# Weight buffers of the expert stages loaded within the mixers, the two up matrices loaded apart, and the second expert's rows turned between the first expert's up matmuls

**Profile.** One profiled execution on the slowest core, in us unless ns is written; L12 is line 12 of the kernel. 1 busy time (PEld: TensorE's weight loads), 2 busy tenths in 40 slices (PEclk: granted clock), 3 DMA queues, 4 the chain that ended last, 5 costly groups with the idle time before them and its releaser, 6 DMA issues.

```text
span 1376.6 us, 30415 instructions
## 1 busy us (share of the span) xinstructions
PE 1218.3 (89%) x13325; PEld 772.6 (56%) x13325; DVE 470.5 (34%) x1160; ACT 280.3 (20%) x709; POOL 153.5 (11%) x211
## 2 busy tenths in 40 slices
PE   6987999958999999859998899998886999999981
PEld 4443445547777777635444444444546777777760
DVE  5668543251000000214355752336734000000024
ACT  2122342110000000012345531224310000000003
POOL 1211120010000000110112321111001000000101
PEclk9999999968999999989999999899976999999996
DMA  9200130069999999962001400121118999999954
GB/s 310 19 6 2 35 152 31 16 237 356 358 398 397 392 396 414 404 230 107 23 8 38 166 12 20 46 77 65 47 51 287 384 361 407 391 394 405 413 235 153
DMA packets 73427, 283.73 MB, mean 206 GB/s; under 512 B 20205, under 2 KB 21277, under 8 KB 65098
## 3 DMA queue, kind: packets, MB, share of 16 engines
q1 hardware_dynamic: 56190, 237.94, 44.9%
q0 software_dynamic: 9216, 31.11, 6.4%
q10 hardware_dynamic: 7884, 12.65, 2.7%
HBM read 257.20 MB, written 24.48 MB: 205 GB/s over the span
## 4 chain that ended last, share of the span: by engine, by line
PE 59%; DMA 12%; issue 8%; DVE 7%; POOL 2%; ACT 1%; SPq 0%; POOLq 0%; ACTq 0%; DVEq 0%
PE bank L1162 21%; DMA slot<-in_moe_w 11%; PE bank L864 9%; PE bank L1178 8%; PE bank L1088 6%; PE bank L1021 2%; PE bank L988 2%; PE bank L1147 2%; PE bank L997 2%; POOL slot L2150 1%; PE bank L1059 1%; PE bank L887 1%; DMA arena<-normed_rows,arena 1%; DMA arena<-expert_rows,arena 1%; PE bank L1099 1%
## 5 line engine op out<-in xcount | busy, mean ns | idle before, releaser
L1162 PE MATMUL bank<-arena,slot 128*64 128x96 f32 x8192 | 358.5, 250 | 19.1 <-DMA slot<-in_moe_w 12.5
L1162 PEld LDWEIGHTS bank<-arena,slot 128*64 128x64 f32 x8192 | 349.7, 139 | 27.0 <-DMA slot<-in_moe_w 15.1
L864 PE MATMUL bank<-slot,xT 128*128 128x512 f32 x512 | 237.2, 619 | 3.1 <-DVE stats L1710 2.0
L864 PEld LDWEIGHTS bank<-slot,xT 128*128 128x128 f32 x512 | 99.6, 199 | 121.6 <-issue 117.6
L1971 DVE TENSOR_TENSOR arena<-arena,bank 128x384 f32<-128x384 f32 x32 | 17.7, 554 | 396.3 <-PE bank L1178 198.2
L1178 PE MATMUL bank<-slot,arena 128*32 128x512 f32 x1056 | 138.7, 600 | 0.7 <-issue 0.7
L1088 PE MATMUL bank<-slot,normed 128*128 128x512 f32 x208 | 96.5, 616 | 3.6 <-issue 1.3
L1459 ACT ACTIVATE arena<-bank 128x384 f32<-128x384 f32 x32 | 15.7, 491 | 404.1 <-PE bank L1162 404.1
L1178 PEld LDWEIGHTS bank<-slot,arena 128*32 128x32 f32 x1056 | 38.2, 111 | 68.5 <-issue 64.4
L2188 POOL DMA_INDIRECT arena<-normed_rows,arena x32 | 29.3, 916 | 409.0 <-PE bank L1147 374.3
L1178 PE MATMUL bank<-xT,arena 128*32 128x512 f32 x480 | 71.6, 594 | 0.0
(11 more groups left out here) (191 smaller groups left out, 1143.5 us busy)
## 6 DMA issues: line engine op xcount, KB each, us to landing
slot<-in_moe_w SPq DMA_DIRECT2D x86, 2048.0 KB, 17.9
xT<-in_moe_w SPq DMA_DIRECT2D x10, 2048.0 KB, 23.8
slot<-in_w_in_odd SPq DMA_DIRECT2D x6, 2048.0 KB, 14.3
slot<-in_w_in_even SPq DMA_DIRECT2D x3, 2048.0 KB, 12.9
expert_rows<-arena ACTq DMA_DIRECT2D x32, 192.0 KB, 10.5
slot<-in_w_out_even SPq DMA_DIRECT2D x2, 2048.0 KB, 11.7
normed_rows<-slot POOLq DMA_DIRECT2D x8, 512.0 KB, 2.9
expert_rows<-arena ACTq DMA_DIRECT2D x32, 128.0 KB, 8.4
```

What stands on the lines that cost most here:

```text
L864: last = nc.tensor.matmul(b[o:o + wide, 0:n], xT[:, k, P * t + o:P * t + o + wide], w[:, k, 0:n], start=(k == 0), stop=(k == KC - 1))
L1162: last = nc.tensor.matmul(bank[o:o + 64, b, CAP * m:CAP * m + CAP], weights(w[par])[:, k, at_:at_ + 64], xgT[:, par, k, :], start=(k == 0) ...
```

**Timings so far.**

| | us |
|---|---|
| median of 3 runs | 1378.71 (1373.52 to 1379.34) |
| the profiled execution | 1378.68 |
| its span in the profile | 1376.6 |
| TensorE busy (PE) | 1218.3 (89%) |
| up matmuls L1162, both layers | 358.5 |
| down matmuls L1178, both layers | 138.7 + 71.6 |
| turning L1147, both layers | 37.8 |

**Task.**

```python
def hier_moe(x, w_group, b_group, w_expert, b_expert, w1, w3, w2):
    ...  # gate: top-1 of 4 groups, then top-2 of the 4 experts in it
    y = jnp.zeros_like(x)
    for e in range(MOE_EXPERTS):           # 16
        hid = jax.nn.silu(x @ w1[e]) * (x @ w3[e])   # 1024 -> 512
        y = y + gate[:, e:e + 1] * (hid @ w2[e])     # 512 -> 1024
    return y
...
for l in range(DEPTH):                     # 2
    ...
    h_p = h_p + y                          # mixer
    ...                                    # h += hier_moe(rmsnorm(h)), both groups of rows together
```

**Modification.** It renumbers the buffers, moves the normalised rows and the router's scratch out of slot 1 and the arena's end to other places of the arena, issues five to six loads of the first two experts before the lists are known (each as soon as its buffer is left), gives w1 and w3 semaphores of their own, so that w1 is reloaded after the first half of the up matmuls, and turns the second expert's rows between the first expert's w1 and w3 matmuls.

```diff
-SB_K, SB_V, SB_Q = 1, 2, 0
-DF_K, DF_V, DF_Q = 4, 1, 2
-OUT_EVEN, OUT_ODD = (0, 4), (0, 4)
-W1, W3, W2 = (1, 3), (2, 5), (4, 0)
+SB_K, SB_V, SB_Q = 1, 4, 0
+DF_K, DF_V, DF_Q = 2, 1, 4
+OUT_EVEN, OUT_ODD = (0, 2), (0, 2)
+W1, W3, W2 = (1, 3), (4, 5), (2, 0)
...
-        xn_of = [(slot[:, 1, 0:3 * DM] if n in (1, 3) else lo[:, 1024:4096]).rearrange("p (r d) -> p r d", r=3)
-                 for n in range(5)]
-        junk_of = [slot[:, 1, 3 * DM:4 * DM] if n in (1, 3) else hi[:, 0:DM] for n in range(5)]
+        XN_AT = (8832, 7808, 9856)
...
         def xn(n, t):
-            return xn_of[n][:, t % 3, :]
+            if n in (1, 3):
+                return arena[:, XN_AT[t % 3]:XN_AT[t % 3] + DM]
+            return lo[:, DM * (1 + t % 3):DM * (2 + t % 3)]
+        def junk(n, t):
+            return xn(n, t) if n in (1, 3) else hi[:, 0:DM]
+        def xn_free(eng, n, t):
+            eng.wait_ge(bank_filled, number[("xT", n, t - 3, 1)] + 1)
+            if n in (1, 3):
+                eng.wait_ge(x_stored[n // 2][t % 3], 16 * (t // 3))
...
+            w3_load(0, 0, 0)
+            w_out_load(w_out_even, OUT_EVEN, (lambda: sp.wait_ge(bank_filled, number[("u", 3)] + 1),
+                                              lambda: None))
             def experts(l, first, then=()):
-                first(W3[0])
-                w_load(moe_w3, W3[0], l, 0, 0)
+                first(W1[0])
+                w1_load(l, 0, 0)
+                if l > 0:
+                    first(W3[0])
+                    w3_load(l, 0, 0)
+                first(W1[1])
+                w1_load(l, 1, 1)
+                first(W3[1])
+                w3_load(l, 1, 1)
                 w2_load(l, 0, 0, first)
-                first(W1[0])
-                w_load(moe_w1, W1[0], l, 0, 0)
-                first(W3[1])
-                w_load(moe_w3, W3[1], l, 1, 1)
+                w2_load(l, 1, 1, first)
                 full = crowded(sp, l)
...
                 with sp.Else():
-                    first(W1[1])
                     sp.wait_ge(xg_turned[l], 1)
-                    w_load(moe_w1, W1[1], l, 1, 1)
-                    w2_load(l, 1, 1, first)
                     w2_ring_load(l, 2)
                     for e in range(NE):
                         if e + 2 < NE:
+                            sp.wait_ge(half_done[l], e + 1)
+                            w1_load(l, ORDER[e + 2], e % 2)
                             sp.wait_ge(up_done[l], e + 1)
-                            w13_load(l, ORDER[e + 2], e % 2)
+                            w3_load(l, ORDER[e + 2], e % 2)
...
             def mixer_left(layer, mech, freed):
                 def wait(s):
-                    key = freed.get(s)
-                    sp.wait_ge(bank_filled, number[key] + 1)
-                    if s == 1:
-                        n = 2 * layer + 1
-                        sp.wait_ge(bank_filled, number[("xT", n, NT - 1, 1)] + 1)
-                        all_x_stored(sp, layer)
-                    if s in (3, 5):
-                        sp.wait_ge(out_read, tiles_before[mech] + NT)
-                        taken(sp, (mech, "oT", NT - 1))
+                    if s == 3:
+                        sp.wait_ge(out_filled, head_no(mech, NT - 1, HEADS[mech] - 1) + 1)
+                        sp.wait_ge(out_pool, 32)
+                    elif s == 5:
+                        sp.wait_ge(bank_filled, number[(mech, "oT", NT - 1)] + 1)
+                    elif s in (0, 2):
+                        sp.wait_ge(bank_filled, number[("y", layer, NT - 1, 1)] + 1)
+                    else:
+                        sp.wait_ge(bank_filled, number[freed[s]] + 1)
                 return wait
...
             def up(l, e, par):
-                pe.wait_ge(w13_in[l][par], 32 * (e // 2) + 32)
                 pe.wait_ge(xgT_ready[l], e + 1)
                 if e >= 2:
                     pe.wait_ge(ghid_done[l], e - 1)
-                for w, b in ((W1, 2 + 2 * par), (W3, 3 + 2 * par)):
+                for w, w_in, b, done in ((W1, w1_in, 2 + 2 * par, half_done), (W3, w3_in, 3 + 2 * par, up_done)):
+                    pe.wait_ge(w_in[l][par], 16 * (e // 2) + 16)
...
-                last.then_inc(up_done[l], 1)
+                    last.then_inc(done[l], 1)
+                    if e == 0 and w is W1:
+                        turn_rows(l, 1, 1, 1)
...
             def own_tokens(l):
                 turn_rows(l, 0, 0, 0)
                 for e in range(NE):
-                    if e + 1 < NE:
+                    if 0 < e < NE - 1:
                         turn_rows(l, e + 1, (e + 1) % 3, (e + 1) % 2)
                     up(l, e, e % 2)
...
             def step_N(n, t):
...
-                        act.wait_ge(bank_filled, number[("dsa" if n == 1 else "diff", "q", NT - 1)] + 1)
+                        act.wait_ge(bank_filled, number[("dsa" if n == 1 else "diff", "qT", NT - 1)] + 1)
+                        act.wait_ge(out_rows, 16 * (2 * NT if n == 1 else 4 * NT))
+                    elif t >= 3:
+                        xn_free(act, n, t)
...
             def own_silu(l, e):
-                act.wait_ge(up_done[l], e + 1)
+                act.wait_ge(half_done[l], e + 1)
...
             def own_hid(l, e):
                 dve.wait_ge(gsilu_done[l], e + 1)
+                dve.wait_ge(up_done[l], e + 1)
```

More of the change, by code:

```diff
@@ L440, in stream_kernel @@
         upper_y = arena[:, 0:5120].rearrange("p (t d) -> p t d", t=NT)
[L442 to L460, removed]
@@ L461, in stream_kernel @@
-        y_rows = arena[:, 9976:9986].bitcast(U32)
-        most_int = arena[:, 9988:9989].bitcast(I32)
-        xn_of = [(slot[:, 1, 0:3 * DM] if n in (1, 3) else lo[:, 1024:4096]).rearrange("p (r d) -> p r d", r=3)
-                 for n in range(5)]
-        junk_of = [slot[:, 1, 3 * DM:4 * DM] if n in (1, 3) else hi[:, 0:DM] for n in range(5)]
+        at_place = arena[:, 3200:4160].rearrange("p (c n) -> p c n", c=2 * NT)
+        chosen = arena[:, 5888:6048].rearrange("p (c n) -> p c n", c=2)
@@ new lines, in stream_kernel @@
+        mask = arena[:, 6048:6128]
+        place = arena[:, 6128:6208]
+        spot = arena[:, 6208:6288]
+        picked = arena[:, 6288:6448].rearrange("p (c n) -> p c n", c=2)
+        token_at = arena[:, 6448:6608].rearrange("p (c n) -> p c n", c=2 * NT)
+        hots = arena[:, 6608:6808].rearrange("p (c g j) -> p c g j", c=2, j=4)
+        place_c = arena[:, 6808:6818]
+        spot_c = arena[:, 6818:6828]
+        row_c = arena[:, 6828:6838]
+        is_lower = arena[:, 6838:6848]
+        turn_of = arena[:, 6848:6864]
@@ L468, in stream_kernel @@
+        upto, ones = spare[:, 512:640], spare[:, 640:768]
+        eq = spare[:, 0:100].rearrange("p (g j) -> p g j", j=4)
+        others = spare[:, 100:200].rearrange("p (g j) -> p g j", j=4)
+        tokens_of = arena[:, 10880:10896].bitcast(U32)
+        y_rows = arena[:, 10896:10906].bitcast(U32)
+        most = arena[:, 10906:10907]
+        most_int = arena[:, 10907:10908].bitcast(I32)
+        XN_AT = (8832, 7808, 9856)
         fin = normed[:, :].rearrange("p (t d) -> p t d", t=NT)
@@ L497, in stream_kernel @@
         vrow_in = sem("vrow_in")
-        w13_in = [[sem(f"{q}_w13_in{l}") for q in ("even", "odd")] for l in range(2)]
+        w1_in = [[sem(f"{q}_w1_in{l}") for q in ("even", "odd")] for l in range(2)]
+        w3_in = [[sem(f"{q}_w3_in{l}") for q in ("even", "odd")] for l in range(2)]
         w2_in = [[sem(f"w2_in{l}{r}") for r in range(3)] for l in range(2)]
@@ L541, in stream_kernel @@
         xgT_ready = [sem(f"xgT_ready{l}") for l in range(2)]
+        half_done = [sem(f"half_done{l}") for l in range(2)]
         up_done = [sem(f"up_done{l}") for l in range(2)]
@@ L681, in w_out_load, with w1_load, w3_load @@
                       .then_inc(slot_in[slots[j]], 16)
[L684 to L694, removed]
+            def w1_load(l, e, par):
+                sp.dma_start(slot[:, W1[par], :].rearrange("p (k n) -> p k n", k=KC),
+                             moe_w1[l, e].rearrange("(p k) n -> p k n", k=KC)).then_inc(w1_in[l][par], 16)
+            def w3_load(l, e, par):
+                sp.dma_start(slot[:, W3[par], :].rearrange("p (k n) -> p k n", k=KC),
+                             moe_w3[l, e].rearrange("(p k) n -> p k n", k=KC)).then_inc(w3_in[l][par], 16)
             def w2_load(l, e, par, first=None):
@@ L725, in experts @@
                             sp.wait_ge(moe_y[l], (2 * i + par + 1) * NT)
-                            w13_load(l, 2 * i + 2 + par, par)
+                            w1_load(l, 2 * i + 2 + par, par)
+                            w3_load(l, 2 * i + 2 + par, par)
                             w2_load(l, 2 * i + 2 + par, par)
@@ L777, in odd_load @@
                   .then_inc(slot_in[s], 16)
-            left = ("y", 0, NT - 1, 1)
-            experts(0, mixer_left(0, "dsa", {1: ("dsa", "q4", 4), 2: ("dsa", "kv4", 4), 0: left, 4: left,
-                                             3: left, 5: left}),
```

(15 more changed lines are left out.)

**Estimate beforehand.** It took full DMA engines, with TensorE neck and neck, to bound the expert stages; about 12 us regained in the first layer and 11 in the second, less 1 us for the mixers, gave 1378.7 - 22 = 1356 us, range 1343 to 1370.

**Effect.** Change in run time: -1.6%.

| | before | after |
|---|---|---|
| median, us | 1379.03 (4 runs) | 1357.03 (4 runs, 1353.52 to 1358.25) |
| ratio | | 0.9844 (95%: 0.9818 to 0.9870) |
| span of the profile, us | 1376.6 | 1356.2 |
| first turned rows to the last down matmul, first layer | 307.9 to 601.3 = 293.4 | 312.2 to 595.3 = 283.1 |
| the same, second layer | 1053.5 to 1347.7 = 294.2 | 1044.7 to 1327.6 = 282.9 |

The two expert stages are 21.5 us shorter by these profiles. The rest of the span is 1.1 us longer: the first mixer came out 4.5 us longer, the second 2.9 us shorter, both within the scatter that the profiles of the experiments show.

The account below looks back on a forecast made before the run.

Parts of the forecast that it names:

- What bounds the stage: Both expert stages: DMA engines full from the first expert on, about 400 GB/s, TensorE idle only in short gaps.
- Two loads moved out of the stage, about 10 us a layer: Expert stages: loading ahead takes two 2 MB loads, 5.2 us each, out of each saturated stage.
- The reload in two steps: Up matrices' reload: first half starts on its own matrix, buffer free 5 us earlier, closing what is left of weight waits.
- The waits for weights: TensorE in the expert stages: gets back waits for weights of 5.3 and 7.2 us in the two layers.
- the gaps beside them: TensorE in the expert stages: some 2 to 4 us a layer of gaps of unknown cause could be got back.
- Gathers: 3 to 4 us a layer: Gathered-row waits (8.1 and 7.1 us): 3 to 4 back, no weights competing with the first gather, second's wait gone.
- The clock: 1 us a layer: TensorE in the expert stages: 1 us a layer of matmuls at the lower clock could be got back.
- The other side: Before the stages: early loads collide with row stores, ScalarE waits, gathers start later, stage length stays; 1382 us, slower 0.03.
- the 1 us charged for the mixers: The mixers outside the expert stages: said to barely change, with 1 us charged against the gain.
- the low second sum: Second layer's expert stage: TensorE's regained time was summed to 11 us, against about 12 in the first layer.

**Why the predicted time was right and several of its reasons were not.**

**The main cause.** The kernel went from 1379.0 to 1357.0 us, where 1356 had been predicted, mainly because the two up matrices of an expert, w1 and w3, 2 MB each, are reloaded and awaited apart. With this and only four loads issued ahead of the router's lists, as many as before, the kernel took 1360.8 us, and its two expert stages were as short as with the whole change (566.3 and 566.0 us in the profiles, 587.5 us before). With the loads moved ahead and the matrices reloaded and awaited together it took 1368.6 us. The two gains, 18.3 and 10.5 us, add up to 28.8 us and not to the 22.0 us measured. Both kernels shorten the same waits for weights; both also hold the rest of the change (new places in memory, the order of the loads), which was not run by itself, so how the 6.8 us divide is not shown.

**What bounds the stage: right.** It was said that the DMA engines are full and TensorE nearly so. The up product of the sixteenth expert in the first layer could not start before 578.4 us, when the second of its matrices had landed, and TensorE had then been idle for 4.04 us. From 340 to 540 us the DMA engines moved 393 GB/s before and 394 after, and TensorE was busy for 196.6 and 196.2 of these 200 us; with the matrices apart and four loads ahead it was 403 GB/s. The change gains little there; it gains ahead of that stretch and at the last expert. The Trainium skill, DMA: Bandwidth & Descriptors, section Bandwidth, gives about 358 GB/s to each core where both cores that share an HBM domain stream. For a single core it has 425 GB/s measured with 16 MB. This kernel runs on one core, and its 393 to 403 GB/s lie between the two.

**Two loads moved out of the stage, about 10 us a layer: the step that failed as a cause.** With the whole change the stream of loads did end so much earlier: the last up matrix landed 260.2 us after the first turned rows instead of 270.5, and 260.1 instead of 270.3 in the second layer. But the two loads alone don't do it, since buffers, not only bytes, set the stream. With the loads moved ahead and the matrices together, all six buffers are full when the lists are ready, so nothing but the third expert's w2, which has a place outside them, can be issued until the first up product is done: no weight load between 309.6 and 325.2 us, and 228 instead of 305 GB/s from 300 to 340 us. The stream then ended 3.7 us earlier in the first layer and 6.5 us in the second. Nor does TensorE need all of the 10 us: with four loads ahead and the matrices apart the last up matrix landed after 267.2 and 266.4 us, and the stages were as long as with the whole change. Whether the loads ahead still add something to the apart reload is open. The intervals of 1357.0 and 1360.8 us overlap; but two more kernels with all loads ahead and the matrices apart, one with the second turn put back and one with the first w3 loaded later, took 1356.0 and 1352.7 us with stages of 564.2 and 562.3 us, the second of them clear of 1360.8 us.

**The reload in two steps: right in kind, far too small.** The prediction had it close what was left of the waits. By itself it gave 18.3 of the 22.0 us. TensorE needs w1 first, and w3 only 5.4 us later; before, w3 was issued first, and both were awaited, though they land 5 to 9 us apart. With the later await alone the kernel took 1364.9 us: the last w3 of the first layer landed as late as the last up matrix before (270.2 and 270.5 us after the first turned rows), but the last up product began at 264.9 instead of 270.5 us. With the earlier issue of w1 alone it took 1366.3 us; the two intervals overlap. The Trainium skill, DMA: Bandwidth & Descriptors, section Rules for kernel authors, advises to issue a DMA early and to wait on its semaphore late. The stages were 17.7 us shorter with the late wait, 10.9 us with the early issue and 21.2 us with both, so the trace agrees.

**The waits for weights: right; the gaps beside them: missed.** The sum counted 5.3 and 7.2 us of waits for weights in the two layers, and they are gone. It also counted 2 to 4 us a layer of gaps of unknown cause. These stayed: before the up matmuls they were 4.6 and 1.4 us before the change and 3.7 and 2.7 us after. Their cause stays open.

**Gathers: 3 to 4 us a layer, missed.** The first gather's wait went from 6.9 to 6.6 us in the first layer and from 6.0 to 6.1 us in the second. No weights had competed with it before either: the fourth load landed at 303.1 us, 4.8 us before the rows were turned. The wait for the second gather (1.2 us, first layer) did go, but one for VectorE's scaling of the turned rows (1.05 us), which the second turn used to cover, came in its place. In the second layer 1.1 of the 7.1 us that the prediction put down to gathers was such a wait for VectorE, and it stayed. Nor did it help to begin the first up product earlier, by turning the second expert's rows only after its w1 half. The clock that TensorE is granted rose from its lower to its upper level 7.7 us after the first turned rows before the change and 8.0 us after it. Before (first turned rows to the end of the first up product, cut where the clock rose; its number is the third from the end):

```profile
307.92:315.60 7.68, 6.48 (x60) 5.97 (x62) 1.92 (x2) 0.00 (x0) 1.81 (x2) 0.50 0.91 298
315.60:325.34 9.74, 9.26 (x218) 8.96 (x215) 0.00 (x0) 0.00 (x0) 0.00 (x0) 1.00 0.99 320
```

And after:

```profile
312.15:320.10 7.95, 6.79 (x69) 6.20 (x71) 0.96 (x1) 0.00 (x0) 0.91 (x1) 0.50 0.92 300
320.10:329.58 9.48, 9.48 (x208) 9.15 (x204) 0.96 (x1) 0.49 (x1) 0.91 (x1) 1.00 0.82 290
```

The first up product starts 2.6 instead of 4.2 us after the first turned rows, so more of it runs at the lower clock, and its 256 matmuls took 8.35 + 5.50 us instead of about 12.7. From the first turn to its end it is 17.4 us either way, and with the turn put back ahead the kernel took 1356.0 us.

**The clock: 1 us a layer, too small.** TensorE's busy time in the two stages fell by 9.1 us, 5.2 of them in the up matmuls (358.5 to 353.3). The granted clock has two levels in the rows, 1.00 (2.4 GHz) and 0.50 (1.2 GHz). Before, the clock fell again after waits of 2.07 and 4.04 us in the first layer and of 1.68 and 4.12 us in the second; the mean granted clock was 0.53 or 0.54 in 339.4 to 343.0, 578.4 to 582.0, 1090.4 to 1094.0 and 1322.5 to 1330.0 us. After, it was 1.00 from 320.1 us to the first stage's end and from 1050.6 us to the second's. Length times the missing share of the clock, an estimate from these rows, gives 8.5 us for the four stretches, nearly all of the 9.1. Windows of the kernel before around the wait for the last expert's weights (the third number from the end is the mean granted clock, then come the DMA share and GB/s):

```profile
574.00:582.00 8.00, 3.96 (x50) 3.58 (x48) 4.00 (x4) 0.59 (x1) 0.00 (x0) 0.79 1.02 398
```

The same stretch of the changed kernel:

```profile
574.00:582.00 8.00, 8.00 (x198) 8.00 (x196) 3.53 (x3) 1.00 (x2) 0.00 (x0) 1.00 1.02 376
```

After the gap the clock lay for a part of the time at the lower level, and the last up product took 12.41 instead of 11.05 us (13.45 instead of 10.98 in the second layer). So the waits for the last weights cost about 4 us twice, and 1.4 and 2.5 us more by the clock.

**The other side**, stores and gathers held up by the loads ahead and 1382 us, didn't come: the first gathers' waits stayed as long as they were.

**Why the number held.** By luck in part. The sum's own terms add up to 11.3 to 14.3 us in the first layer, where it says 12, but to 13.2 to 16.2 us in the second, where it says 11; with the 1 us charged for the mixers they would have given 1349 to 1355 us (and 1378.7 - 22 is 1356.7). What came were 12.4 us less of idle time in the stages, about as much as the waits for weights alone (5.3 + 7.2), and 9.1 us less of busy time. So the terms that brought nothing (gathers and gaps, 10 to 16 us) were made up for by the busy time, 9.1 us less where the prediction had given 2 to the clock, and by the low second sum.

**What to carry to other kernels.**

When TensorE runs neck and neck with a stream of loads, look at what each product needs first: give each matrix its own semaphore, issue the one needed first as soon as its own buffer is free, and await the other only at its first use. Moving loads ahead of a stage until its ring of buffers is full need not shorten the stream by their bytes (here by 3.7 and 6.5 us where 10.4 were reckoned, with the matrices still together); ask when the next buffer is left, and count the DMA engines' idle time until then. And where two measures remove the same wait, run each alone before adding their gains.

**What the runs showed that was not expected.**

- The stretches outside the expert stages scatter by microseconds between kernels: the router's list product of the first layer began at 297.8, 300.4 and 302.1 us in three kernels whose first mixers are the same, and the second mixer, from the last down matmul to the next list product, took 440.3, 443.4 and 445.6 us in three others with the same second mixer. A difference of 4 us in one pair of profiles says nothing there.
- The length of an idle gap of TensorE did not tell what it cost the 256 matmuls behind it. Behind gaps of 2.09, 2.93, 4.04, 4.12 and 5.03 us the up product of the last expert took 12.44, 12.43, 12.41, 13.45 and 12.44 us, against 10.8 to 11.05 without a gap; behind one of 2.20 us, in the kernel with the later await alone, it took 10.83. The mean granted clock was 0.62 in the 4 us behind the gap of 2.09 us and 1.00 behind that of 2.20. What decides it stays open.
